# Moving MLA's angles and sines, and two weight splits, among the steps around the query projection's operand

## The chip, the cores and the metric

The kernel runs on one core of a Trainium2 chip. The metric is the device time of one execution in microseconds. Of before there are three timed runs and one profiled execution; all times in this text come from these.

The core has five engines that run their own instruction queues in order: TensorE (PE in the rows; its weight loads are PEld), VectorE (DVE), ScalarE (ACT), GpSimd (POOL) and SyncE (SP), which issues the weight loads from memory. They meet only at semaphores.

## What is computed

The reference is two transformer layers and a third block on 256 tokens of width 1024. The change lies in the second layer's mixer, multi-head latent attention (MLA). Cut to what matters:

```python
def odd_mixer(x, positions, w_in, q_norm_g, w_q_b, kv_norm_g, w_kv_b, w_out):
    p = x @ w_in
    cq = p[..., :MLA_Q_RANK]                                   # 768
    ckv = p[..., MLA_Q_RANK:MLA_Q_RANK + MLA_KV_RANK]          # 256
    k_pe = p[..., MLA_Q_RANK + MLA_KV_RANK:]                   # 32
    q = (rms_norm(cq, q_norm_g) @ w_q_b).reshape(B, S, MLA_HEADS, MLA_NOPE + MLA_ROPE)
    kv = (rms_norm(ckv, kv_norm_g) @ w_kv_b).reshape(B, S, MLA_HEADS, MLA_NOPE + MLA_V)
    ...
    ang = positions.astype(jnp.float32)[..., None] * inv_freq
    cos, sin = jnp.cos(ang), jnp.sin(ang)
    q_pe = apply_rope(q_pe, cos[:, :, None, :], sin[:, :, None, :])
    k_pe = apply_rope(k_pe, cos, sin)
    ...
```

## The kernel before

**Split products.** A product in float32 is made of three matmuls of rounded halves (`mm3`, lines 433 to 435): high by high, high by low, low by high. So every weight piece is split before TensorE uses it: ScalarE rounds the raw piece to its high half (`act_split`, line 387), then VectorE subtracts that from the raw piece for the low half (`dve_split`, line 400). The operand of a product, transposed, is split in the same way.

**Buffers.** SyncE loads raw pieces in order into a ring of three buffers; a piece's buffer is free when the low half of the piece three before is made. The split halves have three slots (`late`, from the first layer's output weights on), so the rounding of a piece waits until TensorE has used the piece three before it (`slot_before`).

**MLA's projections.** `pe_mla_projections` (line 1817) is TensorE's order: the product of x with `mla_w_in` (tag `min`, four pieces), the 32 columns of the rope key (`mpe`), the transposes of the normed result CQ (`cq`, first for tokens 0 to 127, then for 128 to 255; eight 128x128 blocks each), the query projection (`mqb`), a small bias matmul, and the key and value projection (`mkv0`, `mkv1`). The query projection has six weight pieces of 128 rows and 1536 columns, `mqb` 0 to 5, the first to the sixth piece in this text. For a piece, TensorE runs two token halves by three column parts of 512 by three matmuls, 18 in all; for the first five pieces both token halves run before the next piece, and each piece waits for its low half.

**The operand.** The transposed CQ lies in four PSUM banks of two 128-row blocks each. `act_scaled` (line 532) and `dve_scaled` (line 555) turn them into the split operand CT in two halves of four blocks. In each half VectorE scales two blocks into TF (line 565) and ScalarE two (line 542), ScalarE rounds all four (line 552, two activations), VectorE subtracts for the low halves (line 573, two instructions). Piece k of the projection takes block k, so the first half serves the first four pieces, and the second half the last two and `mkv`.

**What sets the order.** ScalarE's and VectorE's orders are written out by hand in `act_mla_projections` (line 1843) and `dve_mla_projections` (line 1929). `act_split(e, i)` and `dve_split(e, i)` split all pieces up to number i that are not yet split; `ahead("mqb", k)` is the piece two behind `mqb` k. Before the change both engines split the first piece between the two token halves of CQ and the second behind them, then make the operand, then the angles, then the other pieces.

**Angles and sines.** `dve_angles` makes, for each token half, the reduced angle in ten instructions on 16 columns (lines 1914 to 1927). Before the last two it waits for ScalarE's two sines of that half (lines 1862 and 1863), which wait for the angle. They need another table of ScalarE, which one ACT_TABLE_LOAD brings. The results are first used in the rotation of the finished queries (`dve_rope`, lines 1891 to 1897).

**Neighbours.** GpSimd loads three small tables for the bias behind the operand's second half (`pool_bias_loads`, line 2189).

Of the kernel before, what the change touches and what calls it, by code (L numbers as in the profile page):

```python
# [14 lines left out]
ACT = mybir.ActivationFunctionType  # L15
# [120 lines left out]
class Book:  # L136
# [16 lines left out]
    def at(self, step):  # L153

        name, value = self.steps[step] if self.sealed else self.steps.get(step, (None, 1))
        return self.sems.get(name), value
# [38 lines left out]
def program(nc, a):  # L195
    ctx = ExitStack()
    with ctx:
# [4 lines left out]
        up, at, now = book.up, book.at, book.now  # L202
# [54 lines left out]
        def vec(half, i):  # L257
            return VEC[:, half, i:i + 1]
# [270 lines left out]
        def tf_half(v):  # L529
            return TF[:, v, :].rearrange("p (c t) -> p c t", c=2)  # L530

        def act_scaled(e, tag, dst, scale, shift, before, tf_before):
            for c in range(2, 8, 4):
                use = (tag, c // 2)
                e.wait_ge(*at(("full", use)))
                step = tf_before if c == 2 else ("xt", (tag, c // 2 - 2))
                if step is not None:
                    e.wait_ge(*at(step))
                for i in range(2):
                    x, y = ps(use)[:, i * 256:i * 256 + 256], TF[:, 1, i * 256:i * 256 + 256]  # L540
                    if shift is None:
                        k = e.activation(y, x, ACT.Copy, scale=scale(c + i))
                    else:
                        k = e.activation(y, x, ACT.Identity, bias=shift(c + i), scale=scale(c + i))  # L544
                k.then_inc(*up("first", ("scaled", use), ("free", use)))
                for v in range(2):
                    use = (tag, c // 2 - 1 + v)
                    e.wait_ge(*at(("scaled", use)))
                    if c == 2 and v == 0:
                        for step in before:  # L550
                            e.wait_ge(*at(step))
                    e.activation(dst[0][:, c - 2 + 2 * v:c + 2 * v, :], tf_half(v), ACT.Copy).then_inc(
                        *up("first", ("first", use)))

        def dve_scaled(e, tag, dst, scale, shift, tf_before):
            for c in range(0, 8, 4):
                use = (tag, c // 2)
                e.wait_ge(*at(("full", use)))
                step = tf_before if c == 0 else ("xt", (tag, c // 2 - 2))
                if step is not None:  # L560
                    e.wait_ge(*at(step))
                for i in range(2):
                    x, y = ps(use)[:, i * 256:i * 256 + 256], TF[:, 0, i * 256:i * 256 + 256]
                    if shift is None:
                        k = e.tensor_scalar(y, x, scale(c + i), None, ALU.mult)
                    else:
                        k = e.tensor_scalar(y, x, scale(c + i), shift(c + i), ALU.mult, ALU.add)
                k.then_inc(*up("rest", ("scaled", use), ("free", use)))
                for v in range(2):
                    use = (tag, c // 2 + v)  # L570
                    hi, lo = (x[:, c + 2 * v:c + 2 * v + 2, :] for x in dst)
                    e.wait_ge(*at(("first", use)))
                    e.tensor_tensor(lo, tf_half(v), hi.bitcast(F32), ALU.subtract).then_inc(  # L573
                        *up("rest", ("xt", use)))
# [1268 lines left out]
        def act_mla_projections(e):  # L1843
            for k0 in range(0, 8, 2):
                act_split(e, ahead("min", k0, k0 < 4))
            act_split(e, place_of["mpe", 0])
            for t in range(2):
                e.wait_ge(*at(("full", ("min", t, 1))))
                e.activation(CQ[:, t, 512:1024], ps(("min", t, 1)), ACT.Copy).then_inc(
                    *up("mla", ("p", t, 512), ("free", ("min", t, 1))))  # L1850
                for j, n in enumerate((768, 256)):
                    acc = ST_MLA[:, 2 * t + j:2 * t + j + 1]
                    e.wait_ge(*at(("cq sum", t, j)))
                    e.activation(acc, acc, ACT.Sqrt, bias=eps_rms, scale=1.0 / n).then_inc(*up("mla", ("cq root", t, j)))
                act_split(e, place_of["mqb", t])
            e.wait_ge(*at(("full", "mpe")))
            e.activation(KPT, ps("mpe")[0:32, 0:256], ACT.Copy).then_inc(*up("mla", "kpt", ("free", "mpe")))
            act_scaled(e, "cq", CT, lambda c: vec(0, 95 + c), None, [], ("xt", ("n1", 3)))
            for t in range(2):
                n_, ang = RT[:, t, 1, :], RT[:, t, 0, :]  # L1860
                e.wait_ge(*at(("angle", t)))
                e.activation(CS[:, t, 1, :], ang, ACT.Sin).then_inc(*up("mla"))
                e.activation(n_, ang, ACT.Sin, scale=0.5).then_inc(*up("mla", ("sine", t)))
            for k0 in range(6):
                act_split(e, ahead("mqb", k0, k0 < 5))
            for t in range(2):
                for j in range(3):
                    use = ("mqb", t, j)
                    e.wait_ge(*at(("full", use)))
                    e.activation(QQ[:, t, 512 * j:512 * j + 512], ps(use), ACT.Copy, scale=MLA_SCALE).then_inc(  # L1870
                        *up("mla", ("free", use), *([("q", t)] if j == 2 else [])))
            for half in range(2):
                act_split(e, ahead(f"mkv{half}", 0))
                for t in range(2):
                    for j in range(2):
                        use, h0 = (f"mkv{half}", t, j), 8 * half + 4 * j
                        src = ps(use).rearrange("p (h n) -> p h n", h=4)
                        e.wait_ge(*at(("full", use)))
                        e.activation(h16(KF[:, t, :])[:, h0:h0 + 4, 0:64], src[:, :, 0:64], ACT.Copy)
                        e.activation(V2[:, t, :].rearrange("p (h n) -> p h n", h=16)[:, h0:h0 + 4, :],  # L1880
                                     src[:, :, 64:128], ACT.Copy).then_inc(
                            *up("mla", ("free", use), *([("kv", t)] if (half, j) == (1, 1) else [])))
# [46 lines left out]
        def dve_mla_projections(e):  # L1929
# [3 lines left out]
            for t in range(2):  # L1933
                both = ST_MLA[:, 2 * t:2 * t + 2]
                e.wait_ge(*at(("full", ("min", t, 0))))
                e.tensor_copy(CQ[:, t, 0:512], ps(("min", t, 0))).then_inc(*up("cq", ("free", ("min", t, 0))))
                e.wait_ge(*at(("p", t, 512)))
                e.wait_ge(*now("cq"))
                parts = [(CQ[:, t, lo:lo + n], ST_MLA[:, 2 * t + j:2 * t + j + 1], QQ[:, t, lo:lo + n])
                         for j, (lo, n) in enumerate(((0, 768), (768, 256)))]  # L1940
                for j, (c, acc, y) in enumerate(parts):
                    e.tensor_tensor_reduce(y, c, c, 1.0, 0.0, ALU.mult, ALU.add, acc).then_inc(
                        *up("cq", ("cq sum", t, j)))
                e.wait_ge(*at(("cq root", t, 1)))
                e.reciprocal(both, both).then_inc(*up("cq"))
                e.wait_ge(*now("cq"))
                for j, (c, acc, y) in enumerate(parts):
                    e.tensor_scalar(c, c, acc, None, ALU.mult).then_inc(*up("cq", *([("cq", t)] if j else [])))
                dve_split(e, place_of["mqb", t])
            dve_scaled(e, "cq", CT, lambda c: vec(0, 95 + c), None, ("xt", ("n1", 2)))  # L1950
            e.wait_ge(*at(("full", "kp")))
            e.tensor_copy(CQ[:, :, 1024:1056], ps("kp")[:, 0:64].rearrange("p (t n) -> p t n", t=2)).then_inc(
                *up("cq", ("free", "kp")))
            dve_angles(e)
            for k0 in range(6):
                dve_split(e, ahead("mqb", k0, k0 < 5))
            for t in range(2):
                e.wait_ge(*at(("q", t)))
                dve_rope(e, h16(QQ[:, t, :])[:, :, 64:96], t, 16).then_inc(*up("rope", ("qr", t)))
                kp = CQ[:, t, 1024:1056].unsqueeze(1)  # L1960
                dve_rope(e, kp, t, 1).then_inc(*up("rope"))
                e.wait_ge(*now("rope"))
                e.tensor_copy(h16(KF[:, t, :])[:, :, 64:96], kp.to_broadcast([P, 16, 32])).then_inc(
                    *up("rope", ("kr", t)))
# [804 lines left out]
```

## Time and profile before

| what | us |
|---|---|
| three runs | 1163.0, 1165.78, 1167.18 |
| their median | 1165.78 |
| the profiled execution | 1162.05 |
| its span, first to last instruction | 1160.3 |
| TensorE busy in it | 1092.9 |
| VectorE busy in it | 725.2 |
| ScalarE busy in it | 518.1 |

The mean granted TensorE clock of the profiled execution is 0.958 of full speed. Its span is the time in which the trace has instructions; 1.75 us of the execution lie around it. Times in the rows count from the start of the span. Busy shares are a mean over stages with different limits; the stretch that the change touches lies between about 513 and 556 us, less than 4% of the span.

### The profile page before, as it was taken

The numbers are of one execution on the slowest core, as the hardware profiler recorded it, in microseconds if no ns is written. First come the engines' busy times: TensorE is split into PE (matmuls) and PEld (weight loads), VectorE is DVE, ScalarE is ACT, GpSimd is POOL, SyncE is SP. The second block draws the span as 40 slices with busy tenths as digits, with TensorE's granted clock in tenths as the row PEclk, the third lists the DMA queues.
The fourth block names the chain that finished last, engine by engine and source line by source line (L and its number), as shares of the span: only waits on it lengthen the run. The fifth ranks groups of instructions, "written<-read, shape, count | busy, mean of one in ns | idle before, by whom it ended". The sixth has DMA issues, their size and how long they took to land.

```text
span 1160.3 us, 16900 instructions
## 1 busy us (share of the span) xinstructions
PE 1092.9 (94%) x7014; PEld 966.3 (83%) x7014; DVE 725.2 (63%) x1002; ACT 518.1 (45%) x738; POOL 132.3 (11%) x151
## 2 busy tenths in 40 slices
PE   7989899988999999889888899999899998999998
PEld 7878898876999988677666899998678777999886
DVE  4576865476776676756774676676655556666443
ACT  4452332254344433535663444443355656555332
POOL 1005752115000000500002200000200000000000
PEclk9898999888999999989999899999989998999999
DMA  9531002233987787345872687778443232555650
GB/s 303 160 108 39 1 1 74 73 112 115 319 280 228 248 278 270 116 141 175 114 213 73 219 289 254 254 242 303 145 145 121 99 109 74 182 182 184 215 181 37
DMA packets 113599, 193.68 MB, mean 167 GB/s; under 512 B 4691, under 2 KB 85090, under 8 KB 113395
## 3 DMA queue, kind: packets, MB, share of 16 engines
q1 hardware_dynamic: 109986, 180.18, 46.7%
q0 software_dynamic: 3248, 11.83, 4.7%
q8 instruction: 56, 0.92, 0.3%
q10 hardware_dynamic: 288, 0.59, 0.1%
q14 instruction: 21, 0.16, 0.0%
HBM read 188.39 MB, written 4.19 MB: 166 GB/s over the span
## 4 chain that ended last, share of the span: by engine, by line
PE 79%; DVE 10%; ACT 5%; issue 2%; DMA 2%; POOL 1%; DVEq 0%; SPq 0%; ACTq 0%; POOLq 0%
PE ps L433 22%; PE ps L434 21%; PE ps L435 21%; PE ps L2042 2%; PE ps L2027 2%; DVE ARR L400 2%; PE ps L1229 2%; DMA ring<-in_ffn_w_gate_up_dram 1%; ACT ARR L387 1%; DVE XL L573 1%; PE ps L2020 1%; PE ps L1239 1%; PE ps L1466 1%; PE ps L1173 1%; ACT TF L544 1%
## 5 line engine op out<-in xcount | busy, mean ns | idle before, releaser
L400 DVE TENSOR_TENSOR ARR<-ring,ARR 128x2048 fp32r<-128x2048 f32 (+3 forms) x142 | 318.0, 2246 | 205.2 <-ACT ARR L387 205.1
L433 PE MATMUL ps<-XH,ARR 128*128 128x256 f32 x1240 | 358.1, 289 | 16.3 <-DVE XL L573 8.5
L387 ACT ACTIVATE ARR<-ring 128x2048 fp32r<-128x2048 f32 (+3 forms) x142 | 265.5, 1875 | 204.6 <-PE ps L435 146.6
L434 PE MATMUL ps<-XL,ARR 128*128 128x256 f32 x1240 | 354.9, 286 | 0.0
L435 PE MATMUL ps<-XH,ARR 128*128 128x256 f32 x1240 | 354.6, 286 | 0.0
L433 PEld LDWEIGHTS ps<-XH,ARR 128*128 128x128 f32 x1240 | 239.8, 193 | 23.5 <-issue 15.6
L434 PEld LDWEIGHTS ps<-XL,ARR 128*128 128x128 f32 x1240 | 239.9, 193 | 0.5 <-issue 0.2
L435 PEld LDWEIGHTS ps<-XH,ARR 128*128 128x128 f32 x1240 | 239.9, 193 | 0.1
L433 PE MATMUL ps<-ARR 128*128 128x512 f32 x420 | 169.2, 403 | 9.6 <-DVE ARR L525 4.6
L434 PE MATMUL ps<-ARR 128*128 128x512 f32 x420 | 167.2, 398 | 0.0
L435 PE MATMUL ps<-ARR 128*128 128x512 f32 x420 | 167.1, 398 | 0.0
L433 PEld LDWEIGHTS ps<-ARR 128*128 128x128 f32 x420 | 79.9, 190 | 32.4 <-issue 11.3
L435 PEld LDWEIGHTS ps<-ARR 128*128 128x128 f32 x420 | 79.8, 190 | 19.2
L434 PEld LDWEIGHTS ps<-ARR 128*128 128x128 f32 x420 | 80.0, 190 | 18.2
L1658 DVE SCALAR_TENSOR_TENSOR AR<-ring,AR 128x1024 f32<-128x1024 f32 x42 | 53.9, 1282 | 1.1
L433 PE MATMUL ps<-ARR,XH 128*128 128x512 f32 x112 | 48.9, 436 | 4.7 <-DVE ARR L400 2.4
L1752 ACT ACTIVATE ARR<-XN 128x512 fp32r<-128x512 f32 x22 | 13.9, 632 | 77.1 <-DVE XN L1771 77.1
L434 PE MATMUL ps<-ARR,XH 128*128 128x512 f32 x112 | 46.9, 418 | 0.0
L435 PE MATMUL ps<-ARR,XL 128*128 128x512 f32 x112 | 46.8, 418 | 0.0
L649 POOL TENSOR_TENSOR X<-XN,GB 128x256 f32<-128x256 f32 x24 | 17.7, 763 | 247.9 <-ACT XN L615 247.9
L1218 POOL TENSOR_TENSOR AR<-AR,CST 128x512 f32<-128x512 f32 x28 | 38.8, 1410 | 23.9 <-DVE AR L1181 14.7
L2042 PE MATMUL ps<-AR 128*64 128x128 f32 x192 | 28.4, 285 | 6.7 <-ACT AR L2072 5.7
(349 smaller groups left out, 1255.5 us busy)
## 6 DMA issues: line engine op xcount, KB each, us to landing
ring<-in_ffn_w_gate_up_dram SPq DMA_DIRECT2D x44, 1024.0 KB, 5.9
ring<-in_w_dram SPq DMA_DIRECT2D x32, 1024.0 KB, 5.2
ring<-in_w_ada_dram SPq DMA_DIRECT2D x24, 1024.0 KB, 5.3
ring<-in_ffn_w_down_dram SPq DMA_DIRECT2D x22, 1024.0 KB, 5.1
ring<-in_even_w_in_dram SPq DMA_DIRECT2D x13, 1024.0 KB, 5.6
ring<-in_w_in_dram SPq DMA_DIRECT2D x9, 1024.0 KB, 5.3
ring<-in_mla_w_q_b_dram SPq DMA_DIRECT2D x6, 768.0 KB, 4.3
ring<-in_even_w_out_dram SPq DMA_DIRECT2D x4, 1024.0 KB, 4.9
```

The costliest lines, as they stand in the source:

```text
L387: e.activation(split(i)[0], raw(i), ACT.Copy).then_inc(*up("hi", ("hi", i)))
L400: e.tensor_tensor(lo, raw(i), hi.bitcast(F32), ALU.subtract).then_inc(*up("lo", ("lo", i), ("raw free", i)))
L433: e.matmul(out, lhs[0], rhs[0], start=first, stop=False)
L434: e.matmul(out, lhs[0], rhs[1], start=False, stop=False)
L435: return e.matmul(out, lhs[1], rhs[0], start=False, stop=last)
L649: e.tensor_tensor(X[:, t, c], XN[:, t, c], GB[:, 0, c], ALU.mult).then_inc(*up("affine"))
L1218: e.tensor_tensor(group(ALA, g), group(AAB, g), bc(f"lvl{lv}"), ALU.mult).then_inc(*up("level", ("al", lv, g)))
L1229: k = e.matmul(b[:, s * P:s * P + P], ALA[:, 4 * g + s, :], ident if lv == 0 else TI[:, 4 * g + s, :], start=True, stop=True)
L1658: k = e.scalar_tensor_tensor(acc, w[:, c, :], CSL[:, k0 + c:k0 + c + 1], acc, ALU.mult, ALU.add)
L1752: e.activation(hi, u, ACT.Copy).then_inc(*up("silu", ("h first", layer, j)))
L2027: k = e.matmul(b[:, TILE[t]], A.q_of(i, t), A.k_of(i, P * (t + 1)), start=True, stop=True)
L2042: k = e.matmul(ps((A.tag, "o", g))[64 * (h % 2):64 * (h % 2) + 64, o + P * t:o + P * t + P], A.v_of(h, j), px[:, (t + j) * P:(t + j) * P + ...
```

## The change

On ScalarE and VectorE alike, the second piece of the query weights is split between the operand's two halves rather than ahead of them, and the third piece right behind the second half. To that end the two scaling functions take the halves that they are to make as an argument. The sines move behind ScalarE's rounding of the fifth piece. The angles move behind VectorE's low half of the fourth piece. No instruction is added or removed, and the orders of TensorE, GpSimd and SyncE stay.

```diff
-        def act_scaled(e, tag, dst, scale, shift, before, tf_before):
-            for c in range(2, 8, 4):
+        def act_scaled(e, tag, dst, scale, shift, before, tf_before, part=(0, 1)):
+            for c in (2 + 4 * n for n in part):
...
-        def dve_scaled(e, tag, dst, scale, shift, tf_before):
-            for c in range(0, 8, 4):
+        def dve_scaled(e, tag, dst, scale, shift, tf_before, part=(0, 1)):
+            for c in (4 * n for n in part):
...
-                act_split(e, place_of["mqb", t])
+                if t == 0:
+                    act_split(e, place_of["mqb", 0])
             e.wait_ge(*at(("full", "mpe")))
             e.activation(KPT, ps("mpe")[0:32, 0:256], ACT.Copy).then_inc(*up("mla", "kpt", ("free", "mpe")))
-            act_scaled(e, "cq", CT, lambda c: vec(0, 95 + c), None, [], ("xt", ("n1", 3)))
-            for t in range(2):
-                n_, ang = RT[:, t, 1, :], RT[:, t, 0, :]
-                e.wait_ge(*at(("angle", t)))
-                e.activation(CS[:, t, 1, :], ang, ACT.Sin).then_inc(*up("mla"))
-                e.activation(n_, ang, ACT.Sin, scale=0.5).then_inc(*up("mla", ("sine", t)))
+            for n in range(2):
+                act_scaled(e, "cq", CT, lambda c: vec(0, 95 + c), None, [], ("xt", ("n1", 3)), (n,))
+                act_split(e, place_of["mqb", 1 + n])
             for k0 in range(6):
                 act_split(e, ahead("mqb", k0, k0 < 5))
+                if k0 == 2:
+                    for t in range(2):
+                        n_, ang = RT[:, t, 1, :], RT[:, t, 0, :]
+                        e.wait_ge(*at(("angle", t)))
+                        e.activation(CS[:, t, 1, :], ang, ACT.Sin).then_inc(*up("mla"))
+                        e.activation(n_, ang, ACT.Sin, scale=0.5).then_inc(*up("mla", ("sine", t)))
...
-                dve_split(e, place_of["mqb", t])
-            dve_scaled(e, "cq", CT, lambda c: vec(0, 95 + c), None, ("xt", ("n1", 2)))
+                if t == 0:
+                    dve_split(e, place_of["mqb", 0])
+            for n in range(2):
+                dve_scaled(e, "cq", CT, lambda c: vec(0, 95 + c), None, ("xt", ("n1", 2)), (n,))
+                dve_split(e, place_of["mqb", 1 + n])
...
-            dve_angles(e)
             for k0 in range(6):
                 dve_split(e, ahead("mqb", k0, k0 < 5))
+                if k0 == 1:
+                    dve_angles(e)
```

On VectorE, from the last step of the normed CQ to the angles, the order before is the following (line 1948 is the norm, ring0 to ring2 are the raw buffers, whose pieces of 1536 columns are the query weights, and ps5 and ps7 the first and third bank of the transposes):

```order
L1948 TENSOR_SCALAR AR<-AR 128x256
L400 TENSOR_TENSOR ARR<-ring1,ARR 128x1536
L565 TENSOR_SCALAR TF<-ps5,VEC 128x256 x2
L573 TENSOR_TENSOR ARR<-TF,ARR 128x512 x2
L565 TENSOR_SCALAR TF<-ps7,VEC 128x256 x2
L573 TENSOR_TENSOR ARR<-TF,ARR 128x512 x2
L1952 COPY AR<-ps1 128x2x32
L1902 CAST AR<-PI 128x2
```

After the change the same place reads so, with lines 4 to 8 further down in the file (1952 is the norm, 1959 the copy, 1906 the cast):

```order
L1952 TENSOR_SCALAR AR<-AR 128x256
L565 TENSOR_SCALAR TF<-ps5,VEC 128x256 x2
L573 TENSOR_TENSOR ARR<-TF,ARR 128x512 x2
L400 TENSOR_TENSOR ARR<-ring1,ARR 128x1536
L565 TENSOR_SCALAR TF<-ps7,VEC 128x256 x2
L573 TENSOR_TENSOR ARR<-TF,ARR 128x512 x2
L400 TENSOR_TENSOR ARR<-ring2,ARR 128x1536
L1959 COPY AR<-ps1 128x2x32
L400 TENSOR_TENSOR ARR<-ring0,ARR 128x1536
L1906 CAST AR<-PI 128x2
```

The second piece (ring1) moved from ahead of the operand's first half to behind it, and the third and fourth pieces (ring2, ring0) stand ahead of the angles, which begin with the cast.

On ScalarE, from the operand's first half to the rounding of the sixth piece, the order before is:

```order
L387 ACTIVATE ARR<-ring1 128x1536
L1857 ACTIVATE AR<-ps4 32x256
L542 ACTIVATE TF<-ps6,VEC 128x256 x2
L552 ACTIVATE ARR<-TF 128x512 x2
L542 ACTIVATE TF<-ps0,VEC 128x256 x2
L552 ACTIVATE ARR<-TF 128x512 x2
L1862 ACT_TABLE_LOAD
L1862 ACTIVATE AR<-AR 128x16
L1863 ACTIVATE AR<-AR 128x16
...
L387 ACTIVATE ARR<-ring2 128x1536
L387 ACTIVATE ARR<-ring0 128x1536
L387 ACTIVATE ARR<-ring1 128x1536
```

After it (1858 is the rope key's copy, 1868 and 1869 are the sines):

```order
L1858 ACTIVATE AR<-ps4 32x256
L542 ACTIVATE TF<-ps6,VEC 128x256 x2
L552 ACTIVATE ARR<-TF 128x512 x2
L387 ACTIVATE ARR<-ring1 128x1536
L542 ACTIVATE TF<-ps0,VEC 128x256 x2
L552 ACTIVATE ARR<-TF 128x512 x2
L387 ACTIVATE ARR<-ring2 128x1536
L387 ACTIVATE ARR<-ring0 128x1536
L387 ACTIVATE ARR<-ring1 128x1536
L1868 ACT_TABLE_LOAD
L1868 ACTIVATE AR<-AR 128x16
L1869 ACTIVATE AR<-AR 128x16
```

The rounding of the second piece stands behind the operand's first half, and those of the third, fourth and fifth (ring2, ring0, ring1) ahead of the table load and the sines.

## Rows read from the trace of the kernel before

**Rows 1.** The page's part 4: shares of the chain that ended last.
```profile
PE 79%; DVE 10%; ACT 5%; issue 2%; DMA 2%; POOL 1%; DVEq 0%; SPq 0%; ACTq 0%; POOLq 0%
```

**Rows 2.** TensorE's timeline: start, busy time, instruction, count, idle before and releaser.
```profile
492.16 0.50 PE L433 MATMUL ps<-ARR,XH 128*128 128x512 f32 x1 [2.20 <-DVE ARR L400]
...
514.92 1.09 PE L503 MATMUL ps<-CST,AR 128*128 128x128 f32 x8 [0.47 <-DVE AR L1948]
...
519.24 0.77 PE L433 MATMUL ps<-ARR 128*128 128x512 f32 x1 [2.98 <-DVE ARR L573]
...
524.37 0.39 PE L433 MATMUL ps<-ARR 128*128 128x512 f32 x1
...
529.71 0.40 PE L435 MATMUL ps<-ARR 128*128 128x512 f32 x1
530.39 0.50 PE L433 MATMUL ps<-ARR 128*128 128x512 f32 x1 [0.28 <-DVE ARR L400]
```

**Rows 3.** Stretches: length, busy time of five engines, granted clock, DMA share, GB/s.
```profile
519.20:524.00 4.80, 4.76 (x11) 3.81 (x12) 3.89 (x13) 3.16 (x5) 1.24 (x3) 0.50 0.28 114
...
493.50:496.80 3.30, 3.30 (x9) 2.56 (x8) 3.01 (x2) 0.00 (x0) 0.00 (x0) 0.50 0.60 150
...
553.90:555.60 1.70, 0.02 (x1) 0.00 (x0) 1.70 (x2) 1.64 (x3) 1.42 (x2) 1.00 0.11 16
555.70:561.00 5.30, 5.30 (x23) 4.33 (x24) 4.34 (x2) 2.69 (x7) 0.00 (x0) 1.00 0.96 100
```

**Rows 4.** VectorE's timeline around the operand and the angles.
```profile
515.16 1.76 DVE L400 TENSOR_TENSOR ARR<-ring,ARR 128x1536 fp32r<-128x1536 f32 x1 [0.29 <-ACT ARR L387]
516.83 0.87 DVE L565 TENSOR_SCALAR TF<-ps,VEC 128x256 f32<-128x256 f32 x2
518.40 1.29 DVE L573 TENSOR_TENSOR ARR<-TF,ARR 128x512 fp32r<-128x512 f32 x2 [0.69 <-ACT ARR L552]
...
522.52 0.15 DVE L1902 CAST AR<-PI 128x2 f32<-128x2 int32 x1
...
524.24 0.18 DVE L1923 TENSOR_SCALAR AR<-AR 128x16 f32<-128x16 f32 x1
...
527.40 0.18 DVE L1927 TENSOR_SCALAR AR<-AR 128x16 f32<-128x16 f32 x1
528.57 5.10 DVE L400 TENSOR_TENSOR ARR<-ring,ARR 128x1536 fp32r<-128x1536 f32 x3 [0.99 <-ACT ARR L387]
```

**Rows 5.** ScalarE's timeline in the same stretch.
```profile
513.65 1.47 ACT L387 ACTIVATE ARR<-ring 128x1536 fp32r<-128x1536 f32 x1
...
515.62 0.84 ACT L542 ACTIVATE TF<-ps,VEC 128x256 f32<-128x256 f32 x2 [0.23 <-PE ps L503]
517.74 1.15 ACT L552 ACTIVATE ARR<-TF 128x512 fp32r<-128x512 f32 x2 [1.28 <-DVE TF L565]
...
521.69 1.28 ACT L1862 ACT_TABLE_LOAD   x1
524.45 0.22 ACT L1862 ACTIVATE AR<-AR 128x16 f32<-128x16 f32 x1 [1.48 <-DVE AR L1923]
...
527.07 2.85 ACT L387 ACTIVATE ARR<-ring 128x1536 fp32r<-128x1536 f32 x2
```

**Rows 6.** ScalarE's timeline early in the program: a table load without a wait behind it.
```profile
56.52 1.28 ACT L936 ACT_TABLE_LOAD   x1
57.81 1.15 ACT L936 ACTIVATE AR<-AR 128x512 f32<-128x512 f32 x2
```

**Rows 7.** Weight loads issued in 505:513 and in 533:536: KB, us to landing.
```profile
ring<-in_mla_w_q_b_dram SPq DMA_DIRECT2D x1, 768.0 KB, 5.9
...
ring<-in_mla_w_kv_b_dram SPq DMA_DIRECT2D x1, 1024.0 KB, 9.2
```

**Rows 8.** The chain that ended last behind the projection: start, length, what.
```profile
545.33 0.61 ACT AR L1870
...
553.44 2.21 DVE ARR L400
```

## The prediction

> **What bounds the kernel now.** I read the chain of work that ended last first: TensorE holds 79% of it, VectorE 10% and ScalarE 5% [rows 1], so an edit on VectorE and ScalarE is worth what it takes out of TensorE's pauses or gives back of its clock. The edit lies in MLA's projections. There I read TensorE's timeline: between the transposes of the second 128 rows of the operand and the first matmul of the query projection it stands for 2.98 us, and the row names line 573, VectorE's low half of the operand, as what ended it. A second, small hole is before the third weight piece: the 36th matmul starts at 529.71, the 37th at 530.39, released by a split of a weight (line 400) [rows 2]. The reader should see two more things in these rows. The matmuls of a piece are 18; from the 13th to the 36th start 23 steps take 5.34 us, 0.232 each. The first 12 take 5.13 us (519.24 to 524.37), 0.427 each, because the granted clock is 0.50 there, the 1.2 GHz level [rows 2, 3]; the steps say that it rose at about 524.2. At full speed 12 would take 2.8 us and the start some 0.1, so the low clock costs 2.25 us here.
>
> Why the pause is that long is read from the two engines that make the operand [rows 4, 5]. VectorE's chain is: low half of the second weight piece 515.16 (1.76 us), scaling of the first half 516.83 (0.87), low halves 518.40. ScalarE rounds the second weight piece at 513.65 (1.47), scales its share of the operand's first half at 515.62, then idles until VectorE's scaling ends and rounds at 517.74. The weight's split stands on the path and the operand behind it.
>
> **The change part by part.** I number the six pieces of the query weights 1 to 6.
>
> *Piece 2 is split behind the operand's first half.* Nothing is removed; one 1.76 us subtraction and one 1.47 us rounding change places with the operand. VectorE's scaling then waits for TensorE alone: two transposes of the second rows. ScalarE, which needs four, got them at 515.62 [rows 5]; eight take 1.09 us [rows 2], so two are there 0.26 us sooner, at 515.36. The scaling ends at 516.23. ScalarE's own scaling still starts at 515.62 and takes 0.84, so its rounding starts at 516.36 (neighbours overlap by 0.1) where it started at 517.74. TensorE's first matmul moves by the same 1.4 us, from 519.24 to 517.84. That is the first term: **1.4 us**.
>
> *Piece 3 is split ahead of the angles.* Now piece 3's rounding waits until 527.07 on ScalarE behind the sines, and its low half is at 528.57 [rows 4, 5]. In the new order: ScalarE rounds piece 2 at about 517.5 to 519.0, VectorE subtracts until 520.8, scales the second half until 521.6, subtracts its low halves until 523.55; ScalarE rounds piece 3 at 522.65 to 524.15, VectorE has its low half at 525.95. TensorE wants piece 2 one piece (18 x 0.232 = 4.2 us plus the low clock) after 517.84, so at 522.1 at the earliest, and piece 3 at 526.3 at the earliest: both are ready. The hole at 530.39 goes: 0.68 us between two starts where 0.232 is usual, and some 0.1 for the start (the matmul shows 0.50 us where its neighbours show 0.39): **0.55 us** [rows 2].
>
> *The clock.* The pause shrinks from 2.98 to 1.58 us, and what the clock does then no row shows for this place, so I bound it. If the low stretch ended when it does now (524.2), TensorE would have started 1.4 us earlier at half speed and 15 matmuls would be slow: 0.65 us lost. If the clock stayed high, as over the 1.70 us pause at 553.9, where it is 1.00 in the pause and in the 5.3 us behind it, 2.25 us are won. Between them lies the pause of 2.20 us that ended at 492.16, behind which the clock is 0.50 from 493.5 to 496.8 [rows 2, 3]: 3.3 us with 8 steps of 0.427 instead of 0.232, 1.55 us lost. I take this, because the rows ahead of this pause are not without holes either (a gap of 0.47 us before the second rows' transposes): 2.25 - 1.55 = **0.7 us**, ends -0.65 and +2.25.
>
> *Angles and sines behind pieces 4 and 5.* 21 small VectorE instructions, one table load and four activations move, none added. The new wait: VectorE's angles stand between pieces 4 and 5 and wait twice for ScalarE's sines, which now stand behind ScalarE's rounding of piece 5, and that waits until TensorE has used piece 2 (three slots). Queued behind the angles is the low half of piece 5. From TensorE's end of piece 2: rounding 1.49, table load 1.28, then 3.13 from the first sine's start (524.45) to the last angle instruction's end (527.58), low half 1.76, hand-overs some 0.15: 7.8 us [rows 4, 5]. TensorE needs pieces 3 and 4 meanwhile, 2 x 18 x 0.232 = 8.35 us. It is hidden with 0.55 us to spare, and nearly all of that cover is TensorE's own work. First angle: VectorE is free of piece 4 at 527.8 and needs 1.9 us for it, so it is there when the table is. If any of this chain is late by more than 0.55 us, each further 0.1 us is paid in full.
>
> By the rows of an unblocked switch the load is all it costs: line 936 loads at 56.52 and its first activation starts at 57.81 [rows 6]. The Trainium skill speaks against the new place (ScalarE: Activation LUTs, What ACT_TABLE_LOAD costs): to the 1283 ns it adds a drain of 1380 ns, 2.66 us a switch. The trace disagrees, 1.29 us from the load's start to the next activation. By the page the chain would be 9.2 us, TensorE would wait 0.85 us for piece 5, and the sum would be 1.8.
>
> *Smaller moves.* The operand's second half comes 1.1 us later (523.55); TensorE reads it first in piece 5. One PSUM bank that holds its third quarter is the bank of the last 3 matmuls of piece 1: free at 521.6, wanted at 523.0, or at 521.3 if the clock stays high (0.3 us paid then). GpSimd's three bias loads wait for the second half, and their matmul comes behind piece 6, some 20 us later: nothing. SP's queue: piece 2's ring buffer is free at 520.8, not 516.9, so piece 5's load is issued 3.9 us later. At 5.9 us to landing it is there at 526.7, at 9.2 at 530.0 [rows 7]; ScalarE wants it at about 527.9. I take nothing; the upper end is 530.0, which leaves 2.1 - 0.55 = 1.55 us on TensorE. The last weights' loads are no later by more than 1.5 us and are not waited for.
>
> *Behind the projection.* ScalarE's eviction at 545.33 releases the rotation, and VectorE reaches the split of the next weight at 553.44 [rows 8]; both hang on TensorE's end of the projection. Everything behind shifts with it, and I see no fixed date that would eat the gain.
>
> **Sum.** 1.4 + 0.55 + 0.7 = 2.65 us. Against the profiled execution, 1162.05 us with a span of 1160.3, that is 1159.4. That execution is 3.7 us under the median of the runs shown, 1165.78, so I take the gain off the median: **1163.1 us**. It is 0.23%, and about 0.3% (3.5 us) is what a measurement of this kernel can tell from no change. The low end of the clock gives 1.3 us (1164.5).
>
> **The rivals.**
> - The clock does not fall behind the shorter pause. For it: 553.9. Against it: the gap and the transposes ahead. Then 1.4 + 0.55 + 2.25 - 0.3 = 3.9 us: 1161.9, and faster by 0.33%.
> - The switch drains as the page has it: 1.8 us, 1163.9. One row speaks against it.
> - The change doesn't bring the operand forward: something other than the split holds VectorE's scaling until 516.8. The idle before it is then shown as TensorE's. Only the hole is won: 0.55, 1165.2. Against it: ScalarE had all four transposes at 515.62.
> - Slower: piece 5's load becomes the wait, at VectorE's and ScalarE's in-order queues. It eats the whole gain when it lands 0.55 + 2.65 = 3.2 us behind 527.9, so takes over 10.3 us from 520.8; if it took 15 us, the time would be 4.7 us longer than the forecast's, 1170.5. For it: 9.2 us where two loads overlapped [rows 7]. Against it: here no other load is in flight when it is issued.
>
> **How the numbers follow.** Forecast 0.55, clock stays high 0.25, page's drain 0.06, operand not earlier 0.07, slower 0.05, and 0.02 for what I don't see. Runs of before alone spread from 1163.0 to 1167.18, so a median can move a case by 1 to 1.5 us: of the forecast some 0.1 falls under the 0.3% bound, and of the first rival some 0.05 above it. Faster 0.31, the same 0.63, slower 0.06. The range from 1160.0 to 1166.5 takes in both clock ends and the operand that isn't earlier.
>
> **What would show it.** In the new profile: TensorE's pause ahead of the query projection about 1.6 us; no pause ahead of piece 3; VectorE's scaling right behind the second rows' transposes; the granted clock low for 0 to 3.4 us behind the pause; no pause of TensorE ahead of piece 5, with its low half ready some 0.5 us earlier. A pause ahead of piece 5 would make the prediction wrong by its length, and a clock that falls in new places later would hide a gain of this size.

## The result, and the profile after

The changed kernel took 1154.67 us in the median of 9 runs (1149.23 to 1155.9), before 1163.0 us in the median of 9 runs; the ratio is estimated at 0.9941 with a 95% interval from 0.992 to 0.9963 (the medians alone differ by 8.3 us, a ratio of 0.9928). That is faster by 0.59%, beyond the 0.3% that can be told from no change, and below the forecast range, which began at 1160.0. Two further comparisons of the same two kernels, told below, gave 0.9968 and 0.9959. So the change is faster, and by some 4 to 5 us when all three are seen together.

The profiled execution after took 1154.1 us, its span is 1152.3 us (before 1162.05 and 1160.3). TensorE's timeline after, to be read against [rows 2] (start, busy time, instruction, count, idle before and releaser):

```profile
514.04 1.10 PE L503 MATMUL ps<-CST,AR 128*128 128x128 f32 x8 [0.47 <-DVE AR L1952]
515.07 0.31 PE L1840 MATMUL ps<-CST,AR 32*128 32x32 f32 x2
516.96 0.47 PE L433 MATMUL ps<-ARR 128*128 128x512 f32 x1 [1.59 <-DVE ARR L573]
...
519.82 0.40 PE L433 MATMUL ps<-ARR 128*128 128x512 f32 x1
...
550.81 0.50 PE L433 MATMUL ps<-ARR 128*128 128x512 f32 x1 [1.78 <-DVE ARR L400]
```

The last of these rows reads so in the trace of before:

```profile
555.69 0.50 PE L433 MATMUL ps<-ARR 128*128 128x512 f32 x1 [1.77 <-DVE ARR L400]
```

The pause ahead of the query projection is 1.59 us, the 13th matmul follows the first by 2.86 us where it was 5.13, because the granted clock stayed high behind the pause, and no pause is left until the second key and value weight (`mkv1`) at 550.81. The stretch with the clock (length, busy time of five engines, granted clock, DMA share, GB/s) and the group of TensorE's lines over the six pieces (instructions, busy time and mean, idle before and releaser) say the same:

```profile
517.00:531.00 14.00, 14.00 (x60) 11.12 (x61) 11.06 (x28) 8.73 (x11) 1.49 (x3) 1.00 0.52 182
```

```profile
L433 PE MATMUL ps<-ARR 128*128 128x512 f32 x36 | 14.4, 400 | 1.6 <-DVE ARR L573 1.6
L435 PE MATMUL ps<-ARR 128*128 128x512 f32 x36 | 14.2, 394 | 0.0
L434 PE MATMUL ps<-ARR 128*128 128x512 f32 x36 | 14.2, 394 | 0.0
```

VectorE's timeline after, against [rows 4]:

```profile
514.52 0.88 DVE L565 TENSOR_SCALAR TF<-ps,VEC 128x256 f32<-128x256 f32 x2 [0.53 <-PE ps L503]
516.13 1.29 DVE L573 TENSOR_TENSOR ARR<-TF,ARR 128x512 fp32r<-128x512 f32 x2 [0.73 <-ACT ARR L552]
518.02 1.76 DVE L400 TENSOR_TENSOR ARR<-ring,ARR 128x1536 fp32r<-128x1536 f32 x1 [0.60 <-ACT ARR L387]
...
531.72 3.42 DVE L400 TENSOR_TENSOR ARR<-ring,ARR 128x1536 fp32r<-128x1536 f32 x2
```

ScalarE's, against [rows 5]:

```profile
515.47 1.15 ACT L552 ACTIVATE ARR<-TF 128x512 fp32r<-128x512 f32 x2
...
525.87 1.49 ACT L387 ACTIVATE ARR<-ring 128x1536 fp32r<-128x1536 f32 x1 [1.36 <-PE ps L435]
527.38 1.28 ACT L1868 ACT_TABLE_LOAD   x1
528.67 0.22 ACT L1868 ACTIVATE AR<-AR 128x16 f32<-128x16 f32 x1
```

VectorE's scaling now waits for TensorE's transposes and begins 0.48 us behind their start, the rounding of piece 5 waits until TensorE has used piece 2, and the table and the first two sines follow it without a gap.

For all kernels below I count from the start of the second rows' transposes (514.92 before, 514.04 after), because what lies ahead is the same program. The table holds the start of the first matmul of each of the six pieces, and of `mkv1`, in us. They are worked out before rounding, so the difference of two printed rows can be 0.01 off:

| kernel | transposes start at | piece 1 | 2 | 3 | 4 | 5 | 6 | mkv1 |
|---|---|---|---|---|---|---|---|---|
| before | 514.92 | 4.31 | 10.83 | 15.46 | 19.74 | 23.93 | 28.11 | 40.77 |
| changed | 514.04 | 2.92 | 7.38 | 11.57 | 15.75 | 19.94 | 24.11 | 36.77 |
| e2, piece 2 alone | 512.79 | 2.92 | 8.73 | 16.44 | 22.27 | 26.47 | 30.67 | 43.33 |
| e3, all but piece 2 | 515.55 | 4.31 | 10.13 | 14.32 | 18.49 | 22.68 | 26.86 | 39.51 |
| e4, before with a filled pause | 516.76 | 4.31 | 8.58 | 15.46 | 21.30 | 25.49 | 29.66 | 42.30 |
| e5, angles early | 513.57 | 2.92 | 8.59 | 12.78 | 18.82 | 23.11 | 27.28 | 39.95 |
| e6, changed with a filled pause | 511.18 | 2.92 | 7.39 | 11.57 | 15.75 | 19.94 | 24.11 | 36.76 |
| e7, sines later | 516.89 | 2.92 | 7.38 | 11.57 | 15.75 | 23.65 | 30.42 | 43.08 |
| e8, mkv1 between the rotations | 516.57 | 2.92 | 7.39 | 11.56 | 15.75 | 19.93 | 24.12 | 34.82 |

The stretch, in what follows, is the time from these transposes to `mkv1`. A piece at full clock is some 4.2 us, piece 1 up to 4.46 (its bank, told below). From piece 1 to 6, anything clearly longer between two columns is a low clock or a pause.

The stretch from the transposes to `mkv1` is 40.77 us before and 36.77 after: 4.0 us. The two spans differ by 8.0. Of the rest, 0.9 us lies ahead of the transposes, where nothing was changed, and 3.1 us behind `mkv1`. There I find places where the clock fell in one execution and not in the other. Two of them in the trace of before:

```profile
599.40:602.60 3.20, 2.90 (x13) 2.54 (x14) 2.07 (x2) 1.13 (x5) 0.00 (x0) 0.50 0.08 17
971.50:978.00 6.50, 5.77 (x27) 5.48 (x27) 4.72 (x5) 5.09 (x5) 0.00 (x0) 0.50 0.00 1
```

The same places in the trace of after:

```profile
594.20:597.40 3.20, 2.53 (x19) 2.03 (x20) 2.90 (x3) 1.99 (x7) 0.00 (x0) 1.00 0.00 0
968.40:971.00 2.60, 2.60 (x24) 2.60 (x23) 1.95 (x1) 2.43 (x2) 0.00 (x0) 1.00 0.01 3
```

Whether that belongs to the change was the first thing to ask. The two further profiles of the changed kernel answer for these places: the clock falls at the first in one (e9, first row) and at the second in the other (e1, second row).

```profile
592.20:595.40 3.20, 3.20 (x16) 2.84 (x17) 2.02 (x2) 0.79 (x5) 0.00 (x0) 0.52 0.15 38
964.20:970.80 6.60, 5.66 (x27) 5.36 (x26) 4.81 (x5) 4.95 (x5) 0.00 (x0) 0.50 0.01 2
```

### The profile page after: what moved, and what is told of

Read it like the earlier page. It is cut to its first block, busy times and chain, and to the rows that moved or that the text cites. A ratio compares the mean times of both kernels' runs of the same rounds, so it can differ in the third digit from the quotient of the medians.

```text
span 1152.3 us, 16900 instructions
## 1 busy us (share of the span) xinstructions
PE 1087.7 (94%) x7014; PEld 962.0 (83%) x7014; DVE 724.5 (63%) x1002; ACT 518.0 (45%) x738; POOL 132.3 (11%) x151
## 4 chain that ended last, share of the span: by engine, by line
PE 80%; DVE 9%; ACT 5%; issue 2%; DMA 2%; POOL 1%; DVEq 0%; SPq 0%; ACTq 0%; POOLq 0%
PE ps L433 22%; PE ps L434 21%; PE ps L435 21%; PE ps L2050 2%; PE ps L2035 2%; PE ps L1229 2%; DVE ARR L400 2%; DMA ring<-in_ffn_w_gate_up_dram 1%; ACT ARR L387 1%; PE ps L1466 1%; PE ps L2028 1%; PE ps L1239 1%; DVE XL L573 1%; PE ps L1173 1%; PE ps L503 1%
## 5 line engine op out<-in xcount | busy, mean ns | idle before, releaser
L2050 PEld LDWEIGHTS ps<-AR 128*64 128x64 f32 x192 | 20.1, 136 | 16.9 <-issue 7.6
```

The source lines that it names most:

```text
L2050: k = e.matmul(ps((A.tag, "o", g))[64 * (h % 2):64 * (h % 2) + 64, o + P * t:o + P * t + P], A.v_of(h, j), px[:, (t + j) * P:(t + j) * P + ...
```

## The experiments

The edits of e2, e3, e5, e7, e8 and e10 are against the changed kernel, that of e4 against before.

**The changed kernel again (e1_again and e9_again_2).** No edit.

> The changed kernel once more, unaltered. Theory A (all of the gain arises between the operand and the third weight piece, up to 4.0 us, and the rest of the first comparison's 7 us is the clock's chance elsewhere): 2 to 4 us faster than before, ratio 0.9965 to 0.998. Theory B (the change also takes low-clock time out of later stretches as a rule): 6 to 8 us, ratio 0.993 to 0.995.

> The changed kernel a third time, beside the next run on the same chip. If the change is worth the 4.0 us of its stretch, less some 1.3 us in those executions in which the clock falls in the 1.6 us pause: 3 to 4 us faster than before, ratio 0.9965 to 0.9975. If the first comparison's 7 us were the rule: 0.994.

Measured: 1156.02 us in the median of 12 runs against 1159.58 of 35 runs of before, ratio 0.9968 (0.9945 to 0.9991); and 1155.61 of 12 against 1160.55 of 20, ratio 0.9959 (0.9937 to 0.998). That is 3.7 and 4.8 us by the ratios, around the 4.0 of the stretch, with intervals that reach down to 0.994; the second lies a little beyond the 3 to 4 us that I expected. In both profiles the stretch is as after (36.83 and 36.77 us). The first comparison's extra is best read as chance: its 9 runs of before have a median of 1163.0 where 86 later ones in three groups have 1159.58, 1159.68 and 1160.55. The mean granted clock points the same way: it is 0.9646 over the changed kernel's 9 runs of the first comparison, 0.9618 and 0.9638 in the repetitions, and 0.9625 and 0.9619 in the runs of before beside these. All 33 runs of the changed kernel have a median of 1155.5 us, all 95 of before 1160.27. That the change takes low-clock time out of later stretches as a rule isn't excluded by these intervals, but nothing in the traces asks for it.

**Piece 2 alone (e2_piece2_only).**

```diff
             for n in range(2):
                 act_scaled(e, "cq", CT, lambda c: vec(0, 95 + c), None, [], ("xt", ("n1", 3)), (n,))
-                act_split(e, place_of["mqb", 1 + n])
+                if n == 0:
+                    act_split(e, place_of["mqb", 1])
...
```

VectorE's order is cut in the same way, and sines and angles stand ahead of the loop over the other pieces as before.

> Piece 2 alone is split behind the operand's first half; piece 3, angles and sines stay in the order of before. Theory A: TensorE starts the query projection 1.4 us earlier, but piece 3's low half comes some 1 us later than before (VectorE has piece 2's subtraction ahead of the second half and the angles), so the third piece starts about 1 us later than before, and a pause of 3 to 5 us stands ahead of it: 0 to 3 us slower than before. If the earlier start were worth its 1.4 us by itself: 1.4 us faster.

Measured: 1163.63 us, ratio 1.0026 (1.0007 to 1.0044): slower beyond its interval, though by less than the 0.3% that I take for the limit. TensorE's timeline, and the stretch with the low clock, in piece 1:

```profile
515.71 0.47 PE L433 MATMUL ps<-ARR 128*128 128x512 f32 x1 [1.59 <-DVE ARR L573]
529.23 0.50 PE L433 MATMUL ps<-ARR 128*128 128x512 f32 x1 [3.36 <-DVE ARR L400]
```

```profile
517.10:520.30 3.20, 3.20 (x10) 2.43 (x9) 2.50 (x4) 1.31 (x4) 0.00 (x0) 0.50 0.21 60
```

The start is 1.39 us earlier, as with the whole change, and worth nothing: piece 3 begins at 16.44 where it began at 15.46, the predicted 1 us later, behind a pause of 3.36 us. Behind that the clock is low once more (piece 3 takes 5.83 us), which makes the stretch 43.33, 2.56 longer than before. The first half of the change gains nothing without the second, and in this trace it loses.

**All but piece 2 (e3_piece2_ahead).**

```diff
-                if t == 0:
-                    act_split(e, place_of["mqb", 0])
+                act_split(e, place_of["mqb", t])
...
-                if t == 0:
-                    dve_split(e, place_of["mqb", 0])
+                dve_split(e, place_of["mqb", t])
```

> Piece 2 stays ahead of the operand as before; piece 3 is split behind the second half, angles and sines stand behind pieces 4 and 5 as in the changed kernel. Theory A: TensorE starts as late as before, the pause ahead of piece 3 goes, and the low clock behind the long pause is paid as before where it falls: 0.4 to 2.5 us faster than before. Theory B: as much as the changed kernel, 6 to 8 us, if it is the moved angles that matter later.

Measured: 1160.83 us, ratio 1.0005 (0.9986 to 1.0023). In the trace the stretch is 39.51 us, 1.26 shorter than before: the pause ahead of piece 3 is gone, and what remains is the long pause ahead of piece 1 and a low clock behind it. TensorE's timeline, and below it the stretch with the low clock:

```profile
519.87 0.47 PE L433 MATMUL ps<-ARR 128*128 128x512 f32 x1 [2.98 <-DVE ARR L573]
```

```profile
520.90:524.10 3.20, 3.20 (x9) 2.49 (x8) 1.90 (x4) 2.77 (x4) 0.71 (x2) 0.50 0.04 15
```

In the times it can't be told from no change; the trace's 1.26 us lies within the interval, the 6 to 8 us of Theory B don't. The gain of the whole change is not in the moved angles and piece 3 alone.

**Before with a filled pause (e4_before_fill).** TensorE runs 20 matmuls whose result is written over, so that it isn't idle ahead of piece 1.

```diff
+        def pe_fill(e):
+            e.wait_ge(*at(("free", ("min", 1, 0))))
+            for _ in range(20):
+                e.matmul(ps(("mqb", 0, 0))[:, 0:256], XH[:, 0, 0:128], XH[:, 1, :], start=True, stop=True)
...
-            pe_rows(e, "mqb", 6, 1536, CT, xt_step("cq"))
+            pe_rows(e, "mqb", 6, 1536, CT, xt_step("cq"), between={0: pe_fill})
```

> The kernel before with 20 idle matmuls of 256 columns in TensorE's pause ahead of the query projection (their result is written over), so that the clock does not fall there. If the low clock adds to the time, as the prediction's sum has it: 1.5 to 2.2 us faster than before. If the third piece's start is set by VectorE whatever TensorE's clock is (piece 3 waits until 530.4 in the trace of before): no difference, the pause ahead of piece 3 grows from 0.4 to 2.5 us.

Measured: 1162.63 us, ratio 1.0014 (0.9995 to 1.0033). This is the run that judges how my sum is put together. The clock did stay high where it was low before, and TensorE's second pause took up what that gave. The stretches (granted clock third from the end), and behind them TensorE's timeline:

```profile
521.00:529.60 8.60, 8.53 (x36) 6.70 (x36) 6.35 (x27) 4.41 (x10) 1.49 (x3) 1.00 0.16 64
533.10:536.30 3.20, 3.20 (x9) 2.52 (x8) 2.40 (x2) 0.03 (x1) 0.00 (x0) 0.50 0.98 294
```

```profile
521.07 0.47 PE L433 MATMUL ps<-ARR 128*128 128x512 f32 x1 [0.39 <-DVE ARR L573]
532.22 0.50 PE L433 MATMUL ps<-ARR 128*128 128x512 f32 x1 [2.54 <-DVE ARR L400]
```

Pieces 1 and 2 are done 2.3 us sooner than before, and piece 3 begins at 15.46, to a hundredth the date of before. In the order of before that date is VectorE's: by [rows 4, 5] its subtraction of piece 3 waits at 528.57 for ScalarE's rounding, which stands behind the sines. What TensorE's clock does ahead of that date does not count there, and behind the longer pause the clock was low.

**Angles early (e5_angles_early).** Pieces 2 and 3 as changed, sines and angles right behind piece 3.

```diff
+            for t in range(2):
+                n_, ang = RT[:, t, 1, :], RT[:, t, 0, :]
...
             for k0 in range(6):
                 act_split(e, ahead("mqb", k0, k0 < 5))
-                if k0 == 2:
-                    for t in range(2):
...
+            dve_angles(e)
             for k0 in range(6):
                 dve_split(e, ahead("mqb", k0, k0 < 5))
-                if k0 == 1:
-                    dve_angles(e)
```

> Pieces 2 and 3 are split as in the changed kernel, but angles and sines stand right behind piece 3, ahead of pieces 4 and 5. If the angles' place is part of the gain: VectorE is with the angles for 5.1 us from about 11.0 us behind the start of the second rows' transposes, piece 4's low half is ready 18.9 us behind that start where TensorE wants it at 15.6, so a pause of 3.3 us ahead of piece 4, and the stretch from the transposes to the second key and value weight's first matmul is 40.1 us (before 40.8, changed 36.8): 0.5 to 1 us faster than before. If the pieces' order alone brings the gain: 36.8 us and 4 us faster.

Measured: 1159.91 us, ratio 1.0004 (0.9977 to 1.0031), the profile's stretch 39.95 (40.1 was expected). Piece 4 begins at 18.82, set by VectorE (18.9 expected). The pause ahead of it is 1.70 us and not 3.3, since this execution's clock was low behind the first pause and TensorE came later to the same date. TensorE's timeline, and the stretch with the low clock:

```profile
516.49 0.77 PE L433 MATMUL ps<-ARR 128*128 128x512 f32 x1 [1.59 <-DVE ARR L573]
532.38 0.50 PE L433 MATMUL ps<-ARR 128*128 128x512 f32 x1 [1.70 <-DVE ARR L400]
```

```profile
516.30:519.50 3.20, 3.01 (x7) 2.49 (x8) 2.60 (x4) 1.94 (x3) 0.00 (x0) 0.50 0.00 0
```

The times don't show the 0.5 to 1 us that was expected. In the trace the angles' place carries 3.2 of the 4.0 us: put one piece earlier on VectorE (and the sines two pieces earlier on ScalarE), they give it back.

**The changed kernel with a filled pause (e6_after_fill).** The same edit as e4 on the changed kernel, with 10 matmuls.

> The changed kernel with 10 idle matmuls of 256 columns in the 1.6 us pause ahead of the query projection, so that the clock can't fall there. In both profiles of the changed kernel it did not fall: if that is the rule, no difference to the changed kernel, 3.5 to 4 us faster than before, the stretch 36.8 us. If the clock falls in a good part of the changed kernel's runs: 4.5 to 5.5 us faster than before.

Measured: 1154.86 us, ratio 0.9974 (0.9954 to 0.9994); the stretch is 36.76. TensorE's first matmul, behind what is left of the pause:

```profile
514.10 0.48 PE L433 MATMUL ps<-ARR 128*128 128x512 f32 x1 [0.20 <-DVE ARR L573]
```

No difference to the changed kernel can be told, whose runs stand in other comparisons. How often the clock falls behind this pause in its runs stays open: one fall costs 1.2 to 1.35 us (e5 and e2 beside the changed kernel at piece 2), and the interval here is 4.6 us wide.

**Sines later (e7_sines_later).** One step later on ScalarE.

```diff
-                if k0 == 2:
+                if k0 == 3:
```

> The changed kernel with the sines one step later on ScalarE, behind the rounding of piece 6, which waits until TensorE has used piece 3. VectorE's low half of piece 5 still stands behind the angles. If the chain piece used, rounding, table, sines, angles, low half is hidden with about 0.5 us to spare in the changed kernel, this step (4.2 us later) puts a pause of 3.6 us ahead of piece 5: the stretch is 40.4 us, 0.2 to 0.6 us faster than before. If the chain has more cover than I think, the pause is smaller by that.

Measured: 1164.55 us, ratio 1.0035 (1.0011 to 1.0059), slower and not 0.2 to 0.6 us faster. The pause is 3.54 us (3.6 expected), but I had left out what it does to the clock, which is low behind it and makes piece 5 take 6.77 us. TensorE's timeline, and the stretch with the low clock:

```profile
540.54 0.80 PE L433 MATMUL ps<-ARR 128*128 128x512 f32 x1 [3.54 <-DVE ARR L400]
```

```profile
539.30:545.90 6.60, 5.36 (x13) 4.20 (x14) 5.06 (x3) 0.91 (x1) 0.00 (x0) 0.50 0.60 186
```

So the stretch is 43.08 and not 40.4 us. The chain through the sines has the cover that I worked out and no more: in the changed kernel VectorE ends piece 5's low half at 533.48 (531.72 + 1.76) and TensorE begins it at 533.98 (514.04 + 19.94), 0.5 us to spare, and the pause came out as this cover has it.

**The next pause (e8_mkv1_between and e10_mkv1_again).** On the changed kernel, VectorE splits `mkv1` and adds the bias between the two rotations.

```diff
+                if t == 0:
+                    dve_split(e, place_of["mkv1", 0])
+                    dve_bias(e)
-            dve_bias(e)
```

> The changed kernel, and VectorE splits the second key and value weight and adds the bias between the two token halves' rotations and not behind both. TensorE's pause of 1.8 us ahead of that weight's matmuls should go: the stretch up to its first matmul 35.0 us instead of 36.8, and 1.5 us faster than the changed kernel, 5 us faster than before, if the attention behind it does not wait for the second rotation, which ends 2.3 us later. If it does, the same as the changed kernel.

> The changed kernel with the second key and value weight split between the two rotations, a second time: its stretch is 1.95 us shorter in the trace, so 1.5 to 2.5 us faster than the changed kernel beside it and 5 to 6 us faster than before. If the gain was the chance of one comparison: no difference to the changed kernel.

Measured: 1154.23 us, ratio to before 0.995 (0.9931 to 0.9969), and 1155.51, ratio 0.9948 (0.9923 to 0.9973). In both traces the pause of 1.78 us ahead of `mkv1` is gone and the stretch is 34.82 and 34.83 us, 1.95 less than in the changed kernel. In e8 VectorE's split of `mkv1` and TensorE's first matmul of it, which has no idle ahead of it, read:

```profile
547.49 2.29 DVE L400 TENSOR_TENSOR ARR<-ring,ARR 128x2048 fp32r<-128x2048 f32 x1 [0.44 <-ACT ARR L387]
```

```profile
551.38 0.40 PE L433 MATMUL ps<-ARR 128*128 128x512 f32 x1
```

Against before it is clearly faster. Against the changed kernel the times don't tell, and the expected 1.5 to 2.5 us don't show: 1155.51 beside 1155.61 on the same chip. The trace says better by 1.95 us up to `mkv1`, the runs of one kernel differ by far more than that, and whether anything of it is given back behind stays open.

## Why the prediction was wrong

The path was right: the operand, the hole ahead of piece 3 and the cover of the sines came as described. Two sizes failed. The clock's term of the sum stood at 0.7 us where the runs show some 2, so the stretch gained 4.0 us and not 2.65. And the gain was taken off a base, 1165.78 us, that was too high by 3 to 6 us; the base weighs more, since the first rival, which has the clock's term right, says 1161.9 us from the same base.

- *The operand 1.4 us earlier*: right. TensorE starts 2.92 us behind the transposes instead of 4.31, 1.39 us. The path was as described: VectorE's scaling waits for the transposes, ScalarE's rounding follows its own scaling without a gap.
- *The hole ahead of piece 3, 0.55 us*: gone, as said.
- *The clock, 0.7 us*: this is the term of the sum that was mis-sized. The first 12 steps of piece 1 take 2.86 us where they took 5.13: 2.27 us were won, less 0.2 for the bank below. The sum also doesn't say that its three terms hold only together. e4 shows that in the order of before the third piece's start is a date of VectorE (15.46 with the low clock and without it), and e2 that the 1.4 us alone is worth nothing. Taken together they make the difference that counts: the gain up to piece 3 is the difference between that date and TensorE's own time in the new order, 11.57 if the clock stays high: 3.9 us. If it falls, piece 2 begins 1.2 to 1.35 us later (8.59 in e5 and 8.73 in e2, 7.38 in the changed kernel), and 2.7 us is left (piece 3 at 12.78 in e5). My 2.65 was thus the case with a fall, and the first rival, 3.9 us, the case without. In six profiles with the 1.59 us pause (the changed kernel's three, e7, e8 and e10) the clock stayed high behind it; in e2 and e5, with the same pause, it fell. So both cases occur, and the chances of 0.55 with a fall and 0.25 without were the wrong way round for these eight. I had taken the nearest row by what lay ahead of the pause; the row of like length, the 1.70 us pause at 553.9 [rows 3], came out right here, but that length decides isn't shown.
- *Angles and sines hidden with 0.55 us to spare*: right, 0.5 us in the trace, and e7 and e5 show what a step later or earlier costs. The new table load at 527.38 is followed by the first sine at 528.67, 1.29 us, and there is no pause ahead of piece 5. By an estimate from the figure of the Trainium skill (ScalarE: Activation LUTs, What ACT_TABLE_LOAD costs), a load and a drain of 1380 ns for every switch, 0.85 us of pause would have stood there. The trace does not agree, and the measurement decides.
- *The bank of the operand's third quarter*: of the 0.3 us that I gave it for a high clock, 0.2 is there: piece 1 takes 4.46 us and its neighbours 4.18, of which the slower first step is 0.08. VectorE reads the bank until 520.57, and the 16th matmul starts at 520.62.
- *Piece 5's load*: no wait. ScalarE's rounding of piece 5 is released by TensorE at 525.87, not by a landing. (In that rival 1170.5 us is 7.4 above the forecast; the 4.7 is the distance to the base.)
- *Nothing given back behind*: right as far as the times show: the two repetitions have 3.7 and 4.8 us, the stretch 4.0.
- *The absolute time*: this is the second step that failed, and it put the time outside the range. I took the gain off 1165.78, the median of three runs; nine runs of before have 1163.0, and the 86 later ones have medians near 1160. Of the 8.4 us between the forecast and the measured 1154.67, 1.3 are the clock's term, 2.8 the base in the same comparison, and 4.3 lie in neither the stretch nor the base. With the base at 1160 and 3.9 us the forecast would have been some 1156, where the two repetitions lie (1156.02 and 1155.61). The profiled execution, 1162.05, was in the text and the nearer base, and a range of 6.5 us was too narrow for a median of three runs that spread over 4.2.

What stays open: whether the first comparison's further time, 4.3 us by its medians and 2.9 by its ratio, is chance alone.

## What to carry to other kernels

- Ahead of a sum, ask for each pause of the bound engine which engine sets its end. If the next pause ends on another engine's date, all that is won ahead of it is lost again up to that date, and moving one step alone can even cost (e2, 2.6 us in the trace); the gain comes when that date is moved too.
- Work that is needed late and waits for other engines belongs behind the last split that the bound engine is about to need, and no step further: here an earlier place gave back 3.2 us of the stretch (e5), and one step later for the sines cost 6.3 (e7), 2.6 of it by the low clock behind the new pause.
- Take the base from many runs or from the profiled execution when the runs spread over more than the gain.

## What I had not expected of the hardware

The same pause of 1.59 us was followed by a granted clock of 1.00 in six profiles and of 0.50 in two, with the same instructions ahead of it; one fall behind it costs 1.2 to 1.35 us. The pause ahead of `mkv1` was 1.74 to 1.78 us in ten profiles, and behind it the clock fell in two, e4 (first row) and e5:

```profile
560.40:563.50 3.10, 3.10 (x9) 2.45 (x8) 3.01 (x2) 0.66 (x2) 0.00 (x0) 0.50 0.96 100
553.70:556.80 3.10, 3.10 (x8) 2.42 (x8) 3.10 (x2) 1.02 (x3) 0.00 (x0) 0.50 0.98 103
```

Over the whole program the runs of one kernel differ by 10 us and more (before from 1155.4 to 1165.4 among 35 runs, the changed kernel from 1149.81 to 1163.05 among 12). So the repetitions, with 47 and 32 runs, show a change of 4 us only within some 2.5 us either way, while its stretch is the same to 0.1 us in three profiles.
